# Low halves of the first expert's gate and up weights: formed on TensorE in float32 instead of on VectorE

**Trace summary.** The page is one execution under the profiler, slowest core; times in us unless marked ns, Lnnn a source line. Parts: engine busy times, 40 slices in busy tenths (PEclk is TensorE's granted clock), DMA queues, the critical chain, the costliest instruction groups (busy, mean ns, idle before and its releaser), DMA issues.

```text
span 879.4 us, 13001 instructions
## 1 busy us (share of the span) xinstructions
PE 834.8 (95%) x4320; PEld 717.6 (82%) x4321; DVE 592.3 (67%) x751; ACT 445.9 (51%) x499; POOL 353.4 (40%) x319
## 2 busy tenths in 40 slices
PE   8999999999999999979999999999999999999950
PEld 6999999998788886558888888888888888888840
DVE  4199999966675654889988994129931451875686
ACT  5212232436732221538898885248832552865552
POOL 1433565472000000025666564226632352563574
PEclk9999999999999999799999999999999999999995
DMA  8211111103548322659999997329982383793655
GB/s 295 56 49 48 48 45 32 43 25 116 183 184 309 144 78 96 143 175 388 371 360 363 369 386 293 53 45 356 374 288 45 92 297 51 253 372 84 236 137 187
DMA packets 61793, 164.18 MB, mean 187 GB/s; under 512 B 9755, under 2 KB 28407, under 8 KB 57670
## 3 DMA queue, kind: packets, MB, share of 16 engines
q1 hardware_dynamic: 52406, 144.64, 45.3%
q0 software_dynamic: 9360, 19.19, 9.7%
HBM read 145.53 MB, written 29.35 MB: 199 GB/s over the span
## 4 chain that ended last, share of the span: by engine, by line
PE 88%; DVE 3%; DMA 3%; POOL 2%; issue 2%; ACT 1%; SPq 0%; DVEq 0%; ACTq 0%; POOLq 0%
PE PS L1904 29%; PE PS L1652 20%; PE PS L1923 15%; PE PS L1831 11%; PE PS L1621 6%; DMA RAW<-sum_rows 2%; PE PS L1802 2%; PE PS L1679 1%; POOL RAW L767 1%; PE PS L1719 1%; PE PS L1628 1%; PE PS L1783 1%; DVE BIG L429 1%; DMA F<-x_rows,MIX 1%; DMA F<-in_x_prompt 1%
## 5 line engine op out<-in xcount | busy, mean ns | idle before, releaser
L1904 PE MATMUL PS<-BIG,TH 128*128 128x512 f32 x1248 | 295.4, 392 | 2.3 <-DVE BIG L355 2.3
L1904 PEld LDWEIGHTS PS<-BIG,TH 128*128 128x128 f32 x1248 | 232.3, 188 | 50.8 <-DVE BIG L355 3.6
L1652 PE MATMUL PS<-BIG,WD 128*128 128x352 f32 x1080 | 177.4, 325 | 0.0
L1652 PEld LDWEIGHTS PS<-BIG,WD 128*128 128x128 f32 x1080 | 174.9, 188 | 0.9
L355 DVE TENSOR_TENSOR BIG<-RAW,BIG 128x2048 fp32r<-128x2048 f32 x64 | 145.0, 2288 | 22.1 <-ACT BIG L1058 22.1
L1923 PE MATMUL PS<-WD,TH 128*128 128x512 f32 x624 | 155.6, 399 | 0.8 <-DVE TH L1528 0.8
L1923 PEld LDWEIGHTS PS<-WD,TH 128*128 128x128 f32 x624 | 113.5, 189 | 23.0 <-DVE TH L1528 1.2
L1058 ACT ACTIVATE BIG<-RAW 128x2048 fp32r<-128x2048 f32 x64 | 119.0, 1908 | 15.3 <-PE PS L1831 7.9
L305 DVE SCALAR_TENSOR_TENSOR PS<-RAW,C,PS 128x512 f32<-128x512 f32 x174 | 115.3, 743 | 0.0
L1831 PE MATMUL PS<-BIG,WD 128*128 128x512 f32 (+1 forms) x432 | 100.7, 392 | 1.7 <-DVE BIG L429 1.7
L1831 PEld LDWEIGHTS PS<-BIG,WD 128*128 128x128 f32 (+1 forms) x432 | 76.7, 179 | 22.7 <-issue 1.3
(11 more groups left out here) (230 smaller groups left out, 920.6 us busy)
## 6 DMA issues: line engine op xcount, KB each, us to landing
RAW<-in_w_gate SPq DMA_DIRECT2D x64, 512.0 KB, 5.5
RAW<-in_w_up SPq DMA_DIRECT2D x64, 512.0 KB, 8.7
MIX<-in_w_down SPq DMA_DIRECT2D x32, 1024.0 KB, 9.9
F<-in_w_in SPq DMA_DIRECT2D x17, 512.0 KB, 4.1
F<-in_x_prompt SPq DMA_DIRECT2D x10, 512.0 KB, 4.7
x_rows<-F SPq DMA_DIRECT2D x9, 512.0 KB, 2.7
sum_rows<-F SPq DMA_DIRECT2D x9, 512.0 KB, 3.6
RAW<-in_w_out SPq DMA_DIRECT2D x4, 1024.0 KB, 6.1
```

What stands on the lines that cost most here:

```text
L1652: mm = pe.matmul(bank(3 * q + g, GRP), win[:, q, ws, c, :], xT[:, xs_, c, g * GRP:(g + 1) * GRP], start=(c == 0 and ws + xs_ == 0), stop=( ...
L1904: mm = pe.matmul(bank(h), xe[:, xs_, c, :], w, start=(c == 0 and xs_ + ws == 0), stop=(c == KD - 1 and xs_ == 1))
```

**Timings so far.**

| what | before |
|---|---|
| time, median of 3 runs | 881.43 us (880.65 to 881.81) |
| the profiled execution | 880.94 us, its span 879.4 us |
| PE busy | 834.8 us (95%) |
| DVE busy | 592.3 us (67%) |
| ACT busy | 445.9 us (51%) |
| share of the chain that ended last, PE | 88% |
| chain: eight unread matmuls (L1628) at 368.81 us | 1.74 us |
| ACT, one rounding copy of a unit (L1058) | 1.9 us |
| DVE, one low half of a unit (L355) | 2.3 us |
| ACT, copy of one PSUM bank of 512 columns to fp32r (L1095) | 0.60 us |

**Computes.**

```python
def hier_moe(x, w_rg, b_rg, w_re, b_re, w_gate, w_up, w_down):
    ...
    g_idx = jnp.argmax(g_logits, axis=-1)
    ...
    top_v, top_i = lax.top_k(e_sel, TOP_K)
    top_w = jax.nn.softmax(top_v, axis=-1) * g_p
    ...
    for e in range(N_EXPERTS):
        h = jax.nn.silu(xt @ w_gate[e]) * (xt @ w_up[e])
        y = y + gate[:, e:e + 1] * (h @ w_down[e])
    return y.reshape(Bsz, T, D)
```

**Patch.** A negated identity is made on ScalarE. In the places of the unread matmuls of the routing, TensorE computes, in float32, identity times raw weights plus negated identity times high half, for the twelve blocks of 128x512 of units 1 to 3, into PSUM banks 0 to 3 in turn; ScalarE copies each result out as the low half. Six blocks stand ahead of the ranking, one ahead of the first-row sum, five behind it, then eight unread matmuls. VectorE forms only units 0, 4 and 5 of expert 0. ScalarE's roundings of units 4 and 5 move in between the copies. The load of expert 1's unit 1 now also waits until the first tile's rows are there.

```diff
+        minus = mx(P)
...
+        PARTS = [(u, j, k) for u in (1, 2, 3) for j in range(2) for k in range(2)]
+
+        def part_of(n):
+            u, j, k = PARTS[n]
+            h, l = unit_parts(u)
+            return (unit[u][:, j * D + k * 512:j * D + (k + 1) * 512], h[:, k, j * 512:(j + 1) * 512],
+                    l[:, k, j * 512:(j + 1) * 512])
...
                     wait_lo(sp, e - 1, u)
+                    if u == 1 and isinstance(e, int):
+                        sp.wait_ge(S("rows_in"), 16)
                     load_unit(sp, e, u)
...
             for u in (1, 2):
                 hi_unit(0, u)
+            act.wait_ge(S("mix_lo"), NT)
+            act.activation(minus, ident, ACT.Copy, scale=-1.0).then_inc(S("minus_ready"), 1)
             turn_copy(NT - 1)
             hi_unit(0, 3)
+
+            def parts_lo(first, end):
+                for n in range(first, end):
+                    act.wait_ge(S("part_summed"), n + 1)
+                    act.activation(part_of(n)[2], bank(n % 4), ACT.Copy
+                                   ).then_inc(S("unit_lo" if n % 4 == 3 else "part_lo"), 1)
             act.wait_ge(S("logits_less"), 1)
             act.activation(g36[4], g36[3], ACT.Exp).then_inc(S("exps"), 1)
+            parts_lo(0, 4)
             act.wait_ge(S("logits_less"), 2)
             act.activation(g9[5], g9[4], ACT.Exp).then_inc(S("exps"), 1)
-            for u in (4, 5):
-                hi_unit(0, u)
+            parts_lo(4, 6)
+            hi_unit(0, 4)
+            parts_lo(6, 12)
+            hi_unit(0, 5)
...
-            for u in range(1, 6):
+            dve.wait_ge(S("unit_lo"), 4)
+            for u in (4, 5):
                 lo_unit(dve, 0, u)
...
-            keep_warm(22, 2)
+            def part_sums(first, end):
+                for n in range(first, end):
+                    raw, hi, _lo = part_of(n)
+                    if n % 4 == 0:
+                        pe.wait_ge(S("unit_hi"), PARTS[n][0] + 1)
+                    if n > 3:
+                        if n % 4 == 3:
+                            pe.wait_ge(S("unit_lo"), n // 4 + 1)
+                        else:
+                            pe.wait_ge(S("part_lo"), 3 * (n // 4 - 1) + n % 4 + 1)
+                    pe.matmul(bank(n % 4), ident, raw, start=True, stop=False)
+                    pe.matmul(bank(n % 4), minus, hi.bitcast(F32), start=False, stop=True).then_inc(S("part_summed"), 1)
+            pe.wait_ge(S("minus_ready"), 1)
+            part_sums(0, 6)
             pe.wait_ge(S("choices"), 5)
...
             mm.then_inc(S("ranked"), 1)
-            keep_warm(8, 2)
+            part_sums(6, 7)
...
             mm.then_inc(S("first_sum"), 1)
-            keep_warm(24, 2)
+            part_sums(7, 12)
+            keep_warm(8, 4)
+            pe.wait_ge(S("part_lo"), 9)
+            pe.wait_ge(S("unit_lo"), 4)
```

**Outcome.** Run time went up by 0.55%.

The changed kernel takes 886.77 us (median of 6, 884.20 to 887.34) where the kernel before takes 881.62 us (6 runs in all): ratio 1.0055, 95% interval 1.0042 to 1.0067, which is 3.7 to 5.9 us more.

The account below looks back on a forecast made before the run. TensorE's in-order queue was taken as the bound: 361.6, plus 0.3, 22.4, 0.9 and 1.7, makes 386.9; some 3 more starts the first tile at 389.9, 7.9 later. Less 3.6, 4.3 us slower: 885.7 us, between 882.6 and 889.0.

Parts of the forecast that it names:

- Main cause: First tile: TensorE's in-order queue with the float32 sums starts it at 389.9 us, 7.9 later; less 3.6, 4.3 us slower.
- Price of a float32 matmul: Sums on TensorE during the routing: 0.86 us per float32 matmul of 512 columns, 20.7 us for the 24 added.
- The half clock: Start of the sums: granted clock 0.50 up to 364 us, mean 0.71 over the next 2, adding 1.7 us.
- The late gather hides: Six parts ahead of the ranking delay the first rows' gather some 6 us, to about 384.5, hidden behind later parts.
- Unread matmuls and the turn: Between sums and first tile: 1.7 us for eight unread matmuls, then some 3 us to turn, round and subtract rows.
- The gain in the tile: First tile: removing VectorE's hold (13.1 us where 42 matmuls take 9.53) gives back some 3.6 us.

**Why the prediction was right.**

It forecast 885.7 us, 4.3 us more; measured were 886.77 us, 5.15 us more by the medians.

- **Main cause: TensorE's float32 sums stand ahead of the first tile in its queue and push it back by more than VectorE's hold cost: right.** With these matmuls alone, unread, in the kernel before, the time rose by 7.3 us (5.8 to 8.8); with cheap unread matmuls in their place in the changed kernel it was 0.1 to 2.5 us under the kernel before. In the changed kernel's trace they fill the chain from 362.13 to 386.34 us, ranking included.
- **Price of a float32 matmul: right.** It said 0.86 us for a float32 matmul of 512 columns, scaled from twelve records of 352 columns that took 3.55 us. At full clock the chain shows 0.86 for each. Eight unread bf16 matmuls of the same size took 1.74 us before, 0.22 each: float32 is about four times as dear. The Trainium skill, "FP8 and Floating Point Precision", section "TensorE Precision Notes", says that true FP32 makes four passes through the array; the trace agrees, with 0.86 against 0.22.
- **The half clock: too small.** It said 1.7 us for what the start of the sums costs at a granted clock of 0.50. The first three matmuls took 2.01, 1.71 and 1.30 us, 2.45 more than three at 0.86: the clock rose later than in the trace of before. With two later matmuls of 0.96 and 1.06 us right behind the ranking's, the sums and the ranking took 24.2 us where it had 23.3.
- **The late gather hides: right.** With six of the twelve blocks ahead of the ranking, it said, the gather of the first tile's rows comes some 6 us later, and nobody waits. The gather was issued at 379.23 instead of 372.52 and the rows were in by 383.5, while TensorE turned to them at 387.9. With the ranking put behind two blocks only, the rows were in by 377.0, and the kernel was 5.9 to 8.9 us slower than the kernel before timed beside it, no better than the change's 3.7 to 5.9.
- **Unread matmuls and the turn: right in sum, not in its parts.** It put 1.7 us for the eight unread matmuls behind the sums, then 3 us to turn, round and subtract the rows: 4.7. Measured are 4.28, from 386.34 to the tile's start at 390.62. In the chain, ScalarE's last copy (0.60) and its rounding of the last weight unit (1.80) stand in the place of the unread matmuls; they end at 388.76. The tile starts 28.49 us behind the last router matmuls, before 20.35, which is 8.1 later; with 0.3 for the negated identity ahead of them it is 8.4, where it said 7.9. The tail that was too long made up for part of the clock that was too short.
- **The gain in the tile: right here.** In the kernel before, TensorE waits inside the first tile for low halves that VectorE still forms; it said that 3.6 us come back. The first 42 matmuls took 9.82 us instead of 13.14, 3.3 less. In time the gain is smaller without the sums: the run with cheap matmuls in their place gained 0.1 to 2.5 us. Its trace shows the second tile's rows as the next wait (0.6 us), behind a gather of gates that took 6.4 us beside 3 MB of loads instead of 2.4; that wait alone doesn't account for the rest.

8.4 less 3.3 makes 5.1 us, and TensorE carries it to the end: the profiled executions' spans differ by 5.2 us. That this meets the 5.15 us of the medians so closely is luck: the changed kernel's time has half a microsecond more outside the span, for which the forecast had no term, and its executions lie between 884.20 and 887.34 us. What stays open is how much a form without TensorE's cost could gain.

**What to carry to other kernels.**

A matmul that nobody reads is free only as long as its queue waits for something else: before giving its place to real work, add up the real work at its own price (float32 operands cost about four bf16 matmuls of the same columns here) and at the clock that the trace grants there, and compare with the wait, not with the busy share. Here some 24 us of sums and ranking stood against 17 us until the rows came, for a hold of 3.3 us. And a hold taken away shows the next one, here a wait of 0.6 us behind a small gather that shares the DMA engines with loads which the faster step had set free.

**What the runs showed of the hardware beyond that.**

- The granted clock rose at different times behind the same router matmuls, though TensorE had work without a gap from then on. Worked out from the mean of the window in which it rose, as one step from 0.50 to 1.00: at about 365.2 us in the kernel before (0.71 over 364 to 366) and at about 366.6 us in the changed kernel (0.85 over 366 to 368), whose last router matmuls ended 0.5 us later. Why it differs isn't shown.
- With TensorE kept busy up to them, at a granted clock of 1.00 from 368 us on, the eight transposes of the first rows took 1.04 us; before, behind a wait of 2.5 us, they took 1.90 us in a window (378.6 to 382) with a mean clock of 0.53.
- An 8 KB indirect gather took 2.4 us to the copy that needs it on idle DMA engines and 6.4 us beside loads of 3 MB.
- Executions of one kernel on one chip differ with the mean granted clock: of thirteen of the kernel before, the three at 0.974 took 879.56 to 881.47 us and the three at 0.979 took 877.73 to 879.34. Where in the kernel the clock differs isn't shown.
